# Norms by a logarithm and an exponential of one table set, read by ScalarE from PSUM, and a mixer's last head handed on tile by tile

## The chip, the cores and the metric

The kernel runs on one core of one Trainium2 chip, as one program. The metric is the device time of an execution in microseconds (us); lower is better. Three runs of the kernel before took 2195.9, 2197.22 and 2197.72 us, so its median is 2197.22 us.

## The reference

One inference step of a two-layer trunk of width 1024, for 512 prompt tokens and 64 sample tokens (8 sequences of 8 tokens), all in 32-bit floats. Each layer does three steps, each on a normed copy of the stream x:

```
x += 0.5 * swiglu(rmsnorm(x, w_a))       # feed-forward of width 2816
x += mixer(rmsnorm(x, w_m))              # layer 0: mLSTM, layer 1: gated linear attention (GLA)
x += 0.5 * swiglu(rmsnorm(x, w_b))
out = rmsnorm(x, w_final)                # after both layers
rmsnorm(x, w) = x * rsqrt(mean(x*x) + 1e-6) * w
```

So there are seven norms over the stream. Each mixer has four heads of key width 128 and value width 256, and every head's output goes through an rmsnorm of its own (over its 256 values), times a gate, before the mixer's output matrix.

## The kernel before

All activations lie in SBUF feature by feature: a tile is 128 features (partitions) by 576 tokens. Every weight and activation is split into a high and a low part, and a product is three matmuls (high*high, high*low, low*high) into two PSUM banks of 288 tokens each (feature_block and split_product, L479). ScalarE writes the high parts of the weights (split, L1185), VectorE the low parts (split, L1753). The order of each engine is written out by hand, and engines meet only at semaphores.

**The stages** are listed by schedule(). A feed-forward is three groups of G (gate and up) and D (down) phases; a mixer is QK (queries, keys, gates), MIX (the heads, with values and output gates computed between their parts) and OUT. first_out is the first pair of blocks of OUT: it runs on tiles 0 to 5 (heads 0 to 2), then on tiles 6 and 7, which are the last head's, in one piece. Between the two it holds the last head's sums and its state updates (tails).

**A stream norm before.** TensorE sums the squares over the features with a matrix of ones (token_sums, L578). VectorE takes the sums out of PSUM, scales them and adds epsilon (L1958), and takes the reciprocal (L1960). ScalarE takes the square root into rstd (norm_root, L1286). The sums stand in PSUM after the first pair of matmuls of the stage that follows, and rstd is applied when the products are taken from PSUM. In mlstm_qk VectorE does norm_variance, then the weight split of pair 2, then before_conv(0) and (1), row_logits (on 4 rows) and the first convolution (taps, L2121). The last norm is done in two halves of 288 tokens (half_variance and half_root, L2594, L2595, L1668; finals, L2602), and SyncE stores each finished tile.

**A head norm before.** In GLA VectorE takes the head's sums from PSUM (variance, L2472); in mLSTM it adds another term to them as well (L2355). ScalarE takes the logarithm and the exponential of minus half of it, in place (root, L1468 and L1469). VectorE multiplies both tiles of the head by that and by the head's weight (normed, L2260), ScalarE copies the high part of both at once (high, L1474), VectorE the low part (low, L2267). For the last head, VectorE takes the first four state updates (L2252) between normed and low.

**ScalarE's tables.** A function has to be in the loaded table set. The kernel names no set; where an instruction needs another set than the one loaded, a load stands before it (ACT_TABLE_LOAD in the trace).

Of the kernel before, what the change touches and what calls it, by code (L numbers as in the profile page):

```python
# [6 lines left out]
D_MODEL = 1024  # L7
SEQ, DEC_BATCH, DEC_SEQ = 512, 8, 8
N_HEADS, DK, DV = 4, 128, 256
# [93 lines left out]
def program(nc, io):  # L103
# [4 lines left out]
    with ctx:  # L108
# [25 lines left out]
        rstd_tok = sb("rstd_tok", [P, TT])  # L134
# [129 lines left out]
        def step(i, half):  # L264
# [26 lines left out]
        xn_hi_done, sq_done, xn_ready, ssq_done, var_ready, rstd_ready = (sem(n) for n in (  # L291
            "xn_hi_done", "sq_done", "xn_ready", "ssq_done", "var_ready", "rstd_ready"))
# [180 lines left out]
        def _(pe):  # L473
# [462 lines left out]
            def first_out(ph, sums, tails):  # L936
# [4 lines left out]
                pe.wait_ge(y_lo, N_HEADS * mixer + 3)  # L941
# [210 lines left out]
            pe.wait_ge(zero_done, 1)  # L1152
# [14 lines left out]
        def _(act):  # L1167
# [145 lines left out]
            def g_phase(j, ph):  # L1313
# [10 lines left out]
                else:  # L1324
# [4 lines left out]
                    norm_root(ph["norm"])  # L1329
# [72 lines left out]
            def mlstm_qk(j, ph):  # L1402
# [4 lines left out]
                gates_copy(0)  # L1407
                split(ph, 1, 0)
                norm_root(ph["norm"])
                first_tap(0)  # L1410
                first_tap(1)
                act.wait_ge(rz_ready, 1)
# [138 lines left out]
            def decay_parts(heads):  # L1551

                for h in heads:
# [23 lines left out]
            def gla_qk(j, ph):  # L1577
                for pp in range(4):
                    split_next(j, pp // 2, pp % 2)
                    if pp == 0:  # L1580
                        gates_copy(1)
                        norm_root(ph["norm"])
# [59 lines left out]
            def last_down(j, ph):  # L1642
# [38 lines left out]
            act.wait_ge(zero_done, 1)  # L1681
# [55 lines left out]
        def _(dve):  # L1737
# [218 lines left out]
            def norm_variance():  # L1956

                own(V.tensor_scalar(T(7).rearrange("p (j n) -> p j n", j=3), ps[:, 0:3, HALF_TOK:HALF_TOK + 192],  # L1958
                                    1.0 / D_MODEL, EPS, ALU.mult, ALU.add))
                V.reciprocal(T(7), T(7)).then_inc(var_ready, 1)  # L1960

            def norm_rstd(n):

                norm_variance()
                dve.wait_ge(rstd_ready, n + 1)

# [18 lines left out]
            def g_phase(j, ph):  # L1985
# [7 lines left out]
                else:  # L1993
                    for m, sums in enumerate((0, None, 1, 2, 3)):
# [9 lines left out]
                        if m == 0:  # L2004
                            norm_rstd(ph["norm"])
# [121 lines left out]
            def mlstm_qk(j, ph):  # L2127
# [4 lines left out]
                norm_variance()  # L2132
                split(ph, 1, 0)
# [4 lines left out]
                row_logits()  # L2138
                taps(0)
# [18 lines left out]
            def gla_qk(j, ph):  # L2158
                for pp in range(4):
                    split_next(j, pp // 2, pp % 2)  # L2160
                    dve.wait_ge(pe_done, ph["base"] + pp + 1)
                    if pp == 0:
                        norm_rstd(ph["norm"])
# [91 lines left out]
            def normed(mixer, h):  # L2255

                dve.wait_ge(hr_ready, N_HEADS * mixer + h + 1)
                for a in range(2):
                    m = 2 * h + a
                    ins = V.scalar_tensor_tensor(T(7 + a), T(7 + a), head_w[:, mixer, m:m + 1], T(9),  # L2260
                                                 ALU.mult, ALU.mult)
                ins.then_inc(y_ready, 1)

            def low(mixer, h):

                dve.wait_ge(y_hi, N_HEADS * mixer + h + 1)
# [460 lines left out]
```

## Time and profile before

| | |
|---|---|
| median of 3 runs | 2197.22 us (2195.9 to 2197.72) |
| the profiled execution | span 2198.8 us from its first instruction to its last; the page gives no other time for it |
| TensorE (PE) busy | 2160.5 us, 98% of the span |
| VectorE (DVE) busy | 1555.5 us, 71% |
| ScalarE (ACT) busy | 951.1 us, 43% |
| GpSimd (POOL) busy | 45.7 us, 2% |
| chain that ended last | PE 91%, DVE 5%, ACT 2% |
| DMA engines | 28.1% of 16 engines' span |

A busy share is an average; the time is read from the places where PE waits, and from what follows the last matmul. In the rows below a bracket at the end of a timeline row is the idle time of that engine just before it, and what ended it.

### The profile page before, as it was taken

To read this page: it belongs to the slowest core of one execution; us is meant where nothing else is said; L and a number is where in the kernel's file an instruction comes from. 1 tells how busy PE (TensorE), PEld (TensorE's weight loads), DVE (VectorE), ACT (ScalarE), POOL (GpSimd) and SP (SyncE) were. 2 spreads that over 40 slices of the span, in tenths; PEclk is the share of its full clock that TensorE was granted. 3 is DMA by queue.
4 is the path that set the end of the run, shared out by engine and by line. 5 is a ranking of instruction groups with operands and counts; after the bars stand their busy time and mean duration, and the time that the engine had idled before them with its cause. 6 is when DMAs were issued, how large, how long until landed. Compare 5 with 4: busy or idle time off the path is not lost.

```text
span 2198.8 us, 40702 instructions
## 1 busy us (share of the span) xinstructions
PE 2160.5 (98%) x16360; PEld 2137.4 (97%) x16360; DVE 1555.5 (71%) x2379; ACT 951.1 (43%) x1495; POOL 45.7 (2%) x50
## 2 busy tenths in 40 slices
PE   7999999999999999999999999999999999999997
PEld 7999999999999999999999999999999899999997
DVE  6898657685555798848679984863776457988485
ACT  5435435454433444515445452544322434445252
POOL 0000000001100000000000000000011100000000
PEclk9999999999999999999999999999999999999999
DMA  5222322224332232222323232232122222223222
GB/s 186 68 88 95 115 67 86 96 82 137 99 118 85 68 102 82 95 87 89 104 70 94 86 96 96 82 101 94 44 96 84 97 77 84 90 87 104 77 86 73
DMA packets 72578, 201.58 MB, mean 92 GB/s; under 512 B 7268, under 2 KB 26980, under 8 KB 72448
## 3 DMA queue, kind: packets, MB, share of 16 engines
q1 hardware_dynamic: 72448, 199.80, 28.1%
q8 instruction: 88, 1.44, 0.3%
q14 instruction: 42, 0.34, 0.1%
HBM read 187.82 MB, written 11.95 MB: 91 GB/s over the span
## 4 chain that ended last, share of the span: by engine, by line
PE 91%; DVE 5%; ACT 2%; issue 1%; DMA 0%; POOL 0%; SPq 0%; DVEq 0%; POOLq 0%
PE ps L479 48%; PE ps L536 32%; PE ps L753 4%; PE ps L608 1%; DVE w_lo L1768 1%; PE ps L784 1%; PE ps L773 1%; PE ps L787 0%; DVE w_lo L1753 0%; PE ps L803 0%; PE ps L617 0%; PE ps L796 0%; PE ps L631 0%; PE ps L797 0%; DMA x<-in_x 0%
## 5 line engine op out<-in xcount | busy, mean ns | idle before, releaser
L479 PE MATMUL ps<-h_lo,w_hi 128*128 128x288 f32 x1616 | 347.0, 294 | 4.1 <-DVE h_hi L2267 4.1
L479 PE MATMUL ps<-h_hi,w_hi 128*128 128x288 f32 x1616 | 346.5, 294 | 0.7 <-DVE w_lo L1753 0.7
L536 PE MATMUL ps<-th_hi,w_hi 128*128 128x288 f32 x1088 | 320.2, 294 | 2.4 <-ACT scratch L1219 2.4
L536 PE MATMUL ps<-th_lo,w_hi 128*128 128x288 f32 x1088 | 320.9, 295 | 0.0
L536 PE MATMUL ps<-th_hi,w_lo 128*128 128x288 f32 x1088 | 319.8, 294 | 0.0
L479 PE MATMUL ps<-h_hi,w_lo 128*128 128x288 f32 x1360 | 290.2, 292 | 0.0
L479 PE MATMUL ps<-xn_hi,w_hi 128*128 128x288 f32 x1152 | 257.2, 300 | 11.6 <-DVE w_lo L1753 8.9
L479 PEld LDWEIGHTS ps<-h_lo,w_hi 128*128 128x128 f32 x1616 | 259.9, 188 | 4.8 <-DVE h_hi L2267 4.5
L479 PEld LDWEIGHTS ps<-h_hi,w_hi 128*128 128x128 f32 x1616 | 259.9, 188 | 1.0 <-DVE w_lo L1753 0.9
L1753 DVE TENSOR_TENSOR w_lo<-raw,w_hi 128x1024 fp32r<-128x1024 f32 x196 | 232.2, 1221 | 36.9 <-ACT w_hi L1185 35.1
L479 PE MATMUL ps<-xn_hi,w_lo 128*128 128x288 f32 x1152 | 251.9, 296 | 0.0
L479 PE MATMUL ps<-xn_lo,w_hi 128*128 128x288 f32 x1152 | 251.7, 296 | 0.0
L1768 DVE TENSOR_TENSOR w_lo<-scratch,w_hi 128x512 fp32r<-128x512 f32 x272 | 181.8, 690 | 84.8 <-ACT w_hi L1200 84.4
L1185 ACT ACTIVATE w_hi<-raw 128x1024 fp32r<-128x1024 f32 x196 | 195.8, 1047 | 105.2 <-PE ps L479 80.5
L536 PE MATMUL ps<-xn_hi,w_lo 128*128 128x288 f32 x816 | 240.4, 295 | 0.0
L536 PE MATMUL ps<-xn_hi,w_hi 128*128 128x288 f32 x816 | 239.9, 294 | 0.0
L536 PE MATMUL ps<-xn_lo,w_hi 128*128 128x288 f32 x816 | 239.9, 294 | 0.0
L479 PEld LDWEIGHTS ps<-h_hi,w_lo 128*128 128x128 f32 x1360 | 217.5, 187 | 0.0
L536 PEld LDWEIGHTS ps<-th_hi,w_hi 128*128 128x128 f32 x1088 | 204.8, 188 | 3.7 <-issue 3.2
L479 PEld LDWEIGHTS ps<-xn_hi,w_hi 128*128 128x128 f32 x1152 | 187.7, 190 | 19.9 <-issue 17.5
L2019 DVE SCALAR_TENSOR_TENSOR x<-ps,x 128x1152 f32<-128x1152 f32 x52 | 70.5, 1356 | 191.9 <-PE ps L479 191.9
L536 PEld LDWEIGHTS ps<-th_hi,w_lo 128*128 128x128 f32 x1088 | 204.4, 188 | 0.0
(288 smaller groups left out, 4119.7 us busy)
## 6 DMA issues: line engine op xcount, KB each, us to landing
raw<-in_w_gate SPq DMA_DIRECT2D x88, 512.0 KB, 3.4
raw<-in_w_up SPq DMA_DIRECT2D x88, 512.0 KB, 4.2
raw<-in_w_down SPq DMA_DIRECT2D x64, 512.0 KB, 3.6
raw<-in_w_mix SPq DMA_DIRECT2D x64, 512.0 KB, 4.2
raw<-in_w_down SPq DMA_DIRECT2D x32, 384.0 KB, 3.2
state_s<-in_state_c SPq DMA_DIRECT2D x4, 1024.0 KB, 7.5
out_c_s<-state_s SPq DMA_DIRECT2D x4, 1024.0 KB, 4.6
state_s<-in_state_g SPq DMA_DIRECT2D x4, 1024.0 KB, 6.1
```

Source lines behind the costliest of these rows:

```text
L479: ins = nc.tensor.matmul(o, a, b[:, c] if c is not None else b, start=first and j == 0, stop=last and j == 2)
L536: ins = nc.tensor.matmul(ps[:, bank, FIRST], left, b_, start=first and k == 0 and j == 0, stop=k == KT_X // 2 - 1 and j == 2, skip_group_c ...
L608: ins = nc.tensor.matmul(ps[:, bank, c * P:(c + 1) * P], left[:, ts], right[:, ts], start=True, stop=True)
L753: ins = nc.tensor.matmul(out, a[:, k, xs], b[:, 2 * half:2 * half + 2, ws], start=k == 0 and j == 0, stop=k == KT_X - 1 and j == 2)
L773: ins = nc.tensor.matmul(ps[:, 4 + c // 2, (c % 2) * DV:(c % 2 + 1) * DV], k_tok[:, c, :], v_tok[:, 1 + c, h * DV:(h + 1) * DV], start=Tru ...
L784: ins = nc.tensor.matmul(out, v_tok[:, 1 + c, vs], att(mixer, h)[:, c * P:(c + 1) * P], start=True, stop=c == 0)
L1185: nc.scalar.activation(w_hi[:, slot, :], raw[:, slot, :], ACT.Copy).then_inc(hi_done, 1)
L1753: V.tensor_tensor(w_lo[:, slot, :], raw[:, slot, :], w_hi[:, slot, :].bitcast(f32), ALU.subtract).then_inc(lo_done, 1)
L1768: return V.tensor_tensor(by_tile(unit(w_lo, half, u)), src, by_tile(unit(w_hi, half, u)).bitcast(f32), ALU.subtract)
L2019: ins = V.scalar_tensor_tensor(xs, ps[:, b:b + 4, 0:HALF_TOK], scale, xs, ALU.mult, ALU.add)
```

## The change

Each stream norm and each GLA head norm is now done by ScalarE alone: a logarithm that reads the sums from PSUM, with the scale and epsilon (a column in SBUF, written by GpSimd at the start) as its scale and bias, and an exponential of minus half. VectorE's variance and reciprocal are gone. The table set that holds both functions is loaded by name ahead of the wait. In mlstm_qk ScalarE does the norm ahead of a weight split, and VectorE does its split of pair 2 after row_logits. The last head of each mixer is copied, split and multiplied tile by tile, and VectorE's low parts come ahead of the state updates.

```diff
-        rstd_tok = sb("rstd_tok", [P, TT])
+        rstd_eps = sb("rstd_eps", [P, TT + 1])
+        rstd_tok, eps = rstd_eps[:, 0:TT], rstd_eps[:, TT:TT + 1]
...
                 tails()
-                pe.wait_ge(y_lo, N_HEADS * mixer + 4)
-                feature_block(0, 0, range(6, 8), Y, KT_X)
-                feature_block(1, 2, range(6, 8), Y, KT_X).then_inc(pe_done, 1)
+                for k in (6, 7):
+                    pe.wait_ge(y_lo, y + k - 5)
+                    feature_block(0, 0, (k,), Y, KT_X)
+                    ins = feature_block(1, 2, (k,), Y, KT_X)
+                ins.then_inc(pe_done, 1)
...
-            def norm_root(n):
-                act.wait_ge(var_ready, n + 1)
-                nc.scalar.activation(rstd[:, :], T(7), ACT.Sqrt).then_inc(rstd_ready, 1)
+            def log_exp_table():
+
+                nc.scalar.preload_act_table_set("natural_log_exp_and_others")
+
+            def norm_root(ph):
+
+                log_exp_table()
+                act.wait_ge(pe_done, ph["base"] + 1)
+                own(nc.scalar.activation(T(7).rearrange("p (j n) -> p j n", j=3), ps[:, 0:3, HALF_TOK:HALF_TOK + 192],
+                                         ACT.Ln, bias=eps, scale=1.0 / D_MODEL))
+                nc.scalar.activation(rstd[:, :], T(7), ACT.Exp, scale=-0.5).then_inc(rstd_ready, 1)
...
                 gates_copy(0)
+                norm_root(ph)
                 split(ph, 1, 0)
-                norm_root(ph["norm"])
                 first_tap(0)
                 first_tap(1)
+                log_exp_table()
...
             def root(mixer, h):
-                act.wait_ge(hvar_ready, N_HEADS * mixer + h + 1)
-                own(nc.scalar.activation(T(9), T(9), ACT.Ln))
+                log_exp_table()
+                if mixer == 0:
+                    act.wait_ge(hvar_ready, h + 1)
+                    own(nc.scalar.activation(T(9), T(9), ACT.Ln))
+                else:
+                    bank = (4, 4, 6, 6)[h]
+                    act.wait_ge(hsum_done, N_HEADS + h + 1)
+                    nc.scalar.activation(cut2(T(9)), ps[:, bank:bank + 2, 0:HALF_TOK], ACT.Ln, bias=eps,
+                                         scale=1.0 / DV).then_inc(hvar_ready, 1)
+                    act.wait_ge(hvar_ready, N_HEADS + h + 1)
                 nc.scalar.activation(T(9), T(9), ACT.Exp, scale=-0.5).then_inc(hr_ready, 1)
...
             def high(mixer, h):
-                act.wait_ge(y_ready, N_HEADS * mixer + h + 1)
-                nc.scalar.activation(y_hi_of(h), T2(7), ACT.Copy).then_inc(y_hi, 1)
+                u = N_HEADS * mixer + h
+                if h < 3:
+                    act.wait_ge(y_ready, 2 * u + 2)
+                    nc.scalar.activation(y_hi_of(h), T2(7), ACT.Copy).then_inc(y_hi, 2)
+                else:
+                    for a in range(2):
+                        act.wait_ge(y_ready, 2 * u + a + 1)
+                        nc.scalar.activation(y_hi_of(h)[:, a, :], T(7 + a), ACT.Copy).then_inc(y_hi, 1)
...
             def decay_parts(heads):
+                log_exp_table()
...
                 def half_root(c):
-                    act.wait_ge(var_ready, N_NORMS + c)
-                    nc.scalar.activation(half_of(rstd[:, :], c), half_of(T(7), c), ACT.Sqrt).then_inc(rstd_ready, 1)
+                    t = half_of(T(7), c)
+                    log_exp_table()
+                    act.wait_ge(fsum_done, c + 1)
+                    own(nc.scalar.activation(t, ps[:, 6 + c, 0:HALF_TOK], ACT.Ln, bias=eps, scale=1.0 / D_MODEL))
+                    nc.scalar.activation(half_of(rstd[:, :], c), t, ACT.Exp, scale=-0.5).then_inc(rstd_ready, 1)
...
             G.memset(vs_lo[SAMPLE:P, :].bitcast(f32), 0.0).then_inc(zero_done, 1)
+            pool.wait_ge(zero_done, 1)
+            G.memset(eps, EPS).then_inc(zero_done, 1)
...
                 dve.wait_ge(pe_done, base + 1)
-                norm_variance()
-                split(ph, 1, 0)
                 dve.wait_ge(rstd_ready, ph["norm"] + 1)
                 V.memset(conv_buf[:, :, CONV_P:CONV_P + TAIL], 0.0)
                 before_conv(0)
                 before_conv(1)
                 row_logits()
+                split(ph, 1, 0)
                 taps(0)
...
                 normed(0, 3)
+                low(0, 3)
                 take_sample_updates(0, 3, 0, 4)
-                low(0, 3)
                 take_sample_updates(0, 3, 1, 6)
```

The two last lines are the same in the GLA mixer. VectorE's low follows high (both tiles at once for heads 0 to 2, one by one for head 3), and normed signals after each tile. The initial waits of TensorE and ScalarE on zero_done go from 1 to 2. norm_variance, norm_rstd, half_variance and GLA's variance are removed with their calls.

## Rows read from the trace of the kernel before

**Rows 1.** The waits, whole kernel: who waits <- for whom: us, times, longest.

```profile
PE ps L479 <- DVE h_hi L2267: 4.1, 2, 2.1
...
PE ps L1118 <- DVE scratch L2588: 3.7, 1, 3.7
...
PE ps L608 <- DVE bc L2453: 2.2, 1, 2.2
...
PE ps L803 <- POOL scratch L1733: 1.7, 4, 1.1
...
PE ps L773 <- DVE k_tok L2460: 0.8, 1, 0.8
...
PE ps L818 <- DVE conv_buf L2113: 0.8, 1, 0.8
...
PE ps L753 <- DVE v_tok L2208: 0.4, 1, 0.4
```

**Rows 2.** The timeline of PE behind the wait for the mLSTM's last head.

```profile
656.20 0.68 PE L479 MATMUL ps<-h_lo,w_lo 128*128 128x288 f32 x2
656.68 0.68 PE L479 MATMUL ps<-h_lo,w_hi 128*128 128x288 f32 x2
...
659.36 0.42 PE L479 MATMUL ps<-h_lo,w_hi 128*128 128x288 f32 x2
659.62 0.43 PE L479 MATMUL ps<-h_hi,w_hi 128*128 128x288 f32 x2
```

**Rows 3.** Stretches: us, busy of PE, PEld, DVE, ACT, POOL; then PEclk.

```profile
654.50:660.00 5.50, 5.45 (x29) 5.45 (x30) 2.01 (x5) 0.00 (x0) 0.00 (x0) 0.69 0.55 186
...
1636.00:1642.00 6.00, 6.00 (x42) 6.00 (x41) 5.38 (x7) 1.81 (x2) 2.41 (x3) 0.77 0.00 0
1710.00:1714.00 4.00, 3.35 (x22) 3.14 (x23) 0.81 (x2) 1.68 (x3) 0.59 (x1) 1.00 0.53 185
...
1748.00:1752.00 4.00, 3.90 (x18) 3.90 (x19) 1.61 (x5) 0.00 (x0) 0.00 (x0) 0.58 0.36 121
```

**Rows 4.** ACT by line and operation: busy us, mean ns, idle before.

```profile
L1274 ACT ACTIVATE xn_hi<-x,norm_w 128x576 fp32r<-128x576 f32 x48 | 34.7, 771 | 135.2 <-DVE x L2019 131.9 <-DMA x<-in_x 3.2
...
L1469 ACT ACT_TABLE_LOAD x8 | 10.3, 1283 | 0.1
```

**Rows 5.** The timeline of mlstm_qk, from the sums on.

```profile
428.55 3.75 DVE L1960 RECIPROCAL scratch<-scratch 128x576 f32<-128x576 f32 x1
...
432.34 0.69 ACT L1286 ACTIVATE rstd<-scratch 128x576 f32<-128x576 f32 x1 [1.27 <-DVE scratch L1960]
...
439.37 2.58 DVE L2121 SCALAR_TENSOR_TENSOR og<-conv_buf,conv_w,og 128x600 f32<-128x600 f32 x3
```

**Rows 6.** The timeline of DVE at the end of mlstm_qk.

```profile
470.55 0.45 DVE L2113 TENSOR_TENSOR conv_buf<-ps,rstd 128x288 f32<-128x288 f32 x1
```

**Rows 7.** The timeline of the last head of the mLSTM mixer.

```profile
647.59 1.28 ACT L1469 ACT_TABLE_LOAD   x1
...
649.60 1.55 DVE L2260 SCALAR_TENSOR_TENSOR scratch<-scratch,head_w 128x576 f32<-128x576 f32 x2 [2.75 <-ACT scratch L1469]
...
651.57 1.66 DVE L2252 SCALAR_TENSOR_TENSOR state_s<-state_s,decays,ps 128x256 f32<-128x256 f32 x4 [0.42 <-PE ps L797]
```

**Rows 8.** The timeline of DVE in the GLA mixer, heads 0 and 2.

```profile
1627.91 0.76 DVE L2472 TENSOR_SCALAR scratch<-ps 128x576 f32<-128x576 f32 x1 [1.30 <-PE ps L803]
1631.42 1.55 DVE L2260 SCALAR_TENSOR_TENSOR scratch<-scratch,head_w 128x576 f32<-128x576 f32 x2 [2.75 <-ACT scratch L1469]
...
1716.38 2.36 DVE L1753 TENSOR_TENSOR w_lo<-raw,w_hi 128x1024 fp32r<-128x1024 f32 x2 [3.70 <-ACT w_hi L1185]
```

**Rows 9.** The timeline of the end, from the last sum on.

```profile
2190.13 1.95 DVE L2595 RECIPROCAL scratch<-scratch 128x288 f32<-128x288 f32 x1
2192.12 0.44 ACT L1668 ACTIVATE rstd<-scratch 128x288 f32<-128x288 f32 x1 [5.19 <-DVE scratch L2595]
2192.59 3.52 DVE L2602 SCALAR_TENSOR_TENSOR x<-x,norm_w,rstd 128x288 f32<-128x288 f32 x8 [0.51 <-ACT rstd L1668]
```

More of the change, by code:

```diff
@@ L289, in program @@
             "even_ready", "u_sum", "u_hi_done", "u_lo_done", "gate_ready", "up_ready"))
-        xn_hi_done, sq_done, xn_ready, ssq_done, var_ready, rstd_ready = (sem(n) for n in (
-            "xn_hi_done", "sq_done", "xn_ready", "ssq_done", "var_ready", "rstd_ready"))
+        xn_hi_done, sq_done, xn_ready, ssq_done, rstd_ready = (sem(n) for n in (
+            "xn_hi_done", "sq_done", "xn_ready", "ssq_done", "rstd_ready"))
         pre_ready, tap_done, conv_ready, tail_done, silu_qk, og_done, gate_hi_done, gate_lo_done = (
@@ L940, in first_out @@
                 pe.wait_ge(psum_free, pair)
-                pe.wait_ge(y_lo, N_HEADS * mixer + 3)
+                y = 2 * (N_HEADS * mixer + 3)
+                pe.wait_ge(y_lo, y)
                 pe.wait_ge(lo_done, 2 * pair + 1)
@@ L1150, in last_down @@
                 sums(1)
-            pe.wait_ge(zero_done, 1)
+            pe.wait_ge(zero_done, 2)
             for ph in PHASES:
@@ L1407, in mlstm_qk @@
                 gates_copy(0)
+                norm_root(ph)
                 split(ph, 1, 0)
-                norm_root(ph["norm"])
                 first_tap(0)
                 first_tap(1)
+                log_exp_table()
                 act.wait_ge(rz_ready, 1)
@@ L1581, in gla_qk @@
                         gates_copy(1)
-                        norm_root(ph["norm"])
+                        norm_root(ph)
                     if pp == 2:
@@ L1679, in last_down @@
                 half_root(1)
-            act.wait_ge(zero_done, 1)
+            act.wait_ge(zero_done, 2)
             nc.scalar.activation(rstd[SAMPLE:P, 0:1], vs_lo[SAMPLE:P, 0:1].bitcast(f32), ACT.Copy)
@@ L1954, in add_squares @@
                     V.tensor_tensor(T(5), T(5), T(6), ALU.add).then_inc(ssq_done, 1)
[L1956 to L1962, printed above, removed]
-                norm_variance()
-                dve.wait_ge(rstd_ready, n + 1)
             def evac_g(ph, i, half):
@@ L2004, in g_phase @@
                         if m == 0:
-                            norm_rstd(ph["norm"])
+                            dve.wait_ge(rstd_ready, ph["norm"] + 1)
                         evac_g(ph, i, half)
@@ L2162, in gla_qk @@
                     if pp == 0:
-                        norm_rstd(ph["norm"])
+                        dve.wait_ge(rstd_ready, ph["norm"] + 1)
                         dve.wait_ge(gates_copied, 2)
@@ L2259, in normed @@
                     m = 2 * h + a
-                    ins = V.scalar_tensor_tensor(T(7 + a), T(7 + a), head_w[:, mixer, m:m + 1], T(9),
-                                                 ALU.mult, ALU.mult)
-                ins.then_inc(y_ready, 1)
+                    V.scalar_tensor_tensor(T(7 + a), T(7 + a), head_w[:, mixer, m:m + 1], T(9),
+                                           ALU.mult, ALU.mult).then_inc(y_ready, 1)
             def low(mixer, h):
-                dve.wait_ge(y_hi, N_HEADS * mixer + h + 1)
-                V.tensor_tensor(y_lo_of(h), T2(7), y_hi_of(h).bitcast(f32), ALU.subtract).then_inc(y_lo, 1)
+                u = N_HEADS * mixer + h
+                if h < 3:
+                    dve.wait_ge(y_hi, 2 * u + 2)
+                    V.tensor_tensor(y_lo_of(h), T2(7), y_hi_of(h).bitcast(f32), ALU.subtract).then_inc(y_lo, 2)
+                else:
+                    for a in range(2):
+                        dve.wait_ge(y_hi, 2 * u + a + 1)
+                        V.tensor_tensor(y_lo_of(h)[:, a, :], T(7 + a), y_hi_of(h)[:, a, :].bitcast(f32),
+                                        ALU.subtract).then_inc(y_lo, 1)
             def mlstm_mix(j, ph):
@@ L2467, in take_updates @@
                     prompt_states(1, h).then_inc(states_ready, 1)
-                def variance(h, bank):
-                    dve.wait_ge(hsum_done, N_HEADS + h + 1)
-                    V.tensor_scalar(cut2(T(9)), ps[:, bank:bank + 2, 0:HALF_TOK], 1.0 / DV, EPS, ALU.mult, ALU.add)\
-                        .then_inc(hvar_ready, 1)
                 split_at(1)
@@ L2506, in gla_mix @@
                     take_prompt(1, h), take_level(h + 2, at + 5)
-                    variance(h, 4)
                     if h == 0:
@@ L2528, in gla_mix @@
                 take_v(ph, 3, 2)
-                variance(2, 6)
                 split_at(8)
@@ L2538, in gla_mix @@
                 take_prompt(1, 3)
-                variance(3, 6)
                 split_at(9)
                 normed(1, 3)
+                low(1, 3)
                 take_sample_updates(1, 3, 0, 4)
-                low(1, 3)
                 take_sample_updates(1, 3, 1, 6)
@@ L2588, in half_sum @@
                         V.tensor_tensor(t, t, half_of(T(6), c), ALU.add).then_inc(ssq_done, 1)
-                def half_variance(c):
-                    t = half_of(T(7), c)
-                    dve.wait_ge(fsum_done, c + 1)
-                    own(V.tensor_scalar(t, ps[:, 6 + c, 0:HALF_TOK], 1.0 / D_MODEL, EPS, ALU.mult, ALU.add))
-                    V.reciprocal(t, t).then_inc(var_ready, 1)
                 def finals(c):
@@ L2619, in last_down @@
                 half_sum(7)
-                half_variance(1)
                 finals(1)
```

2 lines of the change are left out of this document (removed).

## Prediction

> **What bounds the kernel now.** The page's busy shares come first: PE works 98% of the span and ScalarE 43%, so an instruction taken off VectorE or ScalarE is worth only what PE waited for it. The waits of PE [rows 1] give the places. From them the timeline of each place gives the chain that ended the wait: the end of mlstm_qk [rows 6], the last head of each mixer [rows 7], GLA heads 0 to 2 [rows 8], and the end of the kernel [rows 9], where PE is done and nothing covers the norm. The last view is the clock: the stretch behind each wait of two us [rows 2, 3].
>
> That view changes the size of the sum. Behind the 2.1 us wait of the mLSTM's last head, pairs of matmuls start 0.48 us apart; a little later they start 0.26 to 0.27 us apart [rows 2]. The granted clock of those 5.5 us is 0.69, a mean of the levels 2.4 and 1.2 GHz; behind the two other waits of two us it is 0.77 and 0.58 [rows 3]. Behind the 1.1 us wait for GpSimd it is 1.00 [rows 1, 3]. So a wait of two us costs its own length and a slow stretch: seven pairs by 0.21 us, 1.5 us [rows 2]. The clock gives 5.5 x 0.31 = 1.7, 6 x 0.23 = 1.4 and 4 x 0.42 = 1.7 us for the three [rows 3]. I take 1.5 each. The 3.7 us wait at the end [rows 1] goes by squares and additions that stay.
>
> **The change part by part.** All times are of the profiled execution.
>
> *Price of the new norm.* No row has a logarithm that reads PSUM with a column as its bias. The nearest is a copy of 576 elements scaled by a column, 0.77 us [rows 4]; the square root of 576 without one takes 0.69 us [rows 5]. Between these ends I take 0.77. For 288 elements: 0.44 without [rows 9], 0.52 with the same surcharge. The exponential is 0.69 or 0.44. Between dependent instructions of one engine I take 0.03 us. The logarithm thus replaces VectorE's 0.76 us step [rows 8] one for one; what goes from a chain is one signal between engines, and the table load between logarithm and exponential, 1.28 us [rows 4, 7], or the reciprocal, 3.75 and 1.95 us [rows 5, 9].
>
> *Stream norms before feed-forwards and gla_qk* (five of the seven). rstd comes some 3 us earlier; PE does not wait there before, so zero. The load stood ahead of the wait before too. If VectorE's head start reached the waits for ScalarE at the first scaled pairs it would gain up to 0.7 us at each of three; VectorE waits for PE in between, so I count zero.
>
> *mlstm_qk.* The sums are out at about 427.8 (0.76 us ahead of the reciprocal [rows 5, 8]). rstd before: 432.34 + 0.69 = 433.0. After: 427.8 + 0.77 + 0.03 + 0.69 = 429.3. VectorE had 439.37 - 432.30 = 7.1 us of work between the reciprocal's end and the first convolution [rows 5] (split of pair 2, before_conv, row_logits); all of it stays, in another order, and now starts at 429.3, so the convolution starts at 436.4, 3.0 us earlier. The split now ends there: pair 1 keeps PE busy for 96 matmuls of 0.133 us, from 427.4 to 440.2 [rows 2], so pair 2's weights have 3.8 us to spare. Queued behind it are only the convolution and one reload of a weight buffer by SyncE, used more than 20 us later. ScalarE's split of pair 2 starts 1.5 us later, covered by the same 3.8 us. The second load by name, ahead of Exp, replaces one that stood there; the one between Exp and Ln goes. Behind it VectorE and ScalarE are a chain to the last before_conv, which ended at 471.0 [rows 6], and PE waited 0.8 us for it [rows 1]. It can't start before pair 3 is done (427.4 + 3 x 12.8 = 465.8) and takes 1.8 us: 467.7 at the earliest, 468.0 by the lead. The wait goes: **0.8 us** (bounds 0.5 and 0.8).
>
> *Last head, both mixers.* mLSTM: Exp starts where its load stood, 647.6 instead of 648.9; normed starts at 648.3 instead of 649.6 [rows 7], and its first tile is out 0.8 us later. ScalarE's halves (0.69) end at 649.8 and 650.6, VectorE's (0.76) at 650.6 and 651.4. PE ends its state updates at 654.55 - 2.06 = 652.5 and finds both; the wait goes. What is late next is state_ready: VectorE's updates still start at 651.57 [rows 7], since PE's update products end the wait for them, and take 2 x 1.66: 654.9. PE asks for it at 652.5 + 24 x 0.133 = 655.7, 0.8 us later. GLA: without VectorE's variance ahead of its split the chain has over 1 us more. Two waits of 4.1 us in all [rows 1] and two slow stretches: **4.1 + 3.0 us**.
>
> *GLA heads 0 to 2.* Head 0: normed started at 1631.42, with sums out at 1627.9 [rows 8]. After: 1627.9 + 0.77 + 0.03 + 0.69 + 0.03 = 1629.4, 2.0 us earlier; take_level behind it too, so the wait of 2.2 shrinks to 0.2. **2.0 + 1.5 us**, since a wait of 0.2 is far under the 1.1 that left the clock alone (bound: 2.0 if it doesn't). Head 1: v_tok waits behind normed, its **0.4 us** go. Head 2: w_lo at 1716.38 had waited 3.70 us for a ScalarE split behind root [rows 8]; 2.0 us earlier, the 0.8 us of k_tok go: **0.8 us**. The waits for GpSimd (1.7 us) start from PE and stay.
>
> *mLSTM heads 0 to 2*: PE waits for neither root nor normed, zero. *decay_parts*: fewer loads, PE has no wait there, zero. *The start*: GpSimd's second fill lies beside the 7 us load of x, zero.
>
> *The end.* The last sum is out at 2189.6. Before: 0.46 + 1.95 + 0.44 and signals, first product at 2192.59 [rows 9]. After: 0.52 + 0.03 + 0.44 + 0.03 = 1.0, product at 2190.7. The load by name stands behind the last square, beside VectorE's two additions and the sum. **1.9 us** (bounds 1.7 and 2.1). Stores follow their products as before.
>
> **Sum:** 0.8 + 7.1 + 3.5 + 0.4 + 0.8 + 1.9 = 14.5 us. The span would go from 2198.8 to 2184.3 us; it lies 1.6 us over the median, which is within what runs differ, so I take the gain off the median: 2197.2 - 14.5 = 2182.7 us.
>
> A rule that speaks against it: by the Trainium skill (ScalarE: Activation LUTs, What ACT_TABLE_LOAD costs) a switch of sets costs a load of about 1283 ns and a drain of about 1380 ns, 2.66 us. The trace agrees on the load, 1283 ns, and disagrees on the rest: normed starts 2.01 us after the load does [rows 7], and load and exponential fill 1.97 of them, so there is no room for a drain. By the page head 0's last 0.2 us would go too (14.7 us), and the load by name at the end would be over only as the last sum comes.
>
> **The rivals.**
>
> *A, forecast: waits and slow stretches go.* 2182.7 us.
>
> *B, the named set isn't used.* If Ln and Exp still get loads of their own, the exponential waits 1.3 us as before. Then head 0 keeps a wait of 1.5 us and the end gains 0.6 instead of 1.9; the last heads hold, by tiles. 14.5 - 1.3 - 1.3 = 11.9, or 10.4 if a wait of 1.5 us still drops the clock: 2185.3 to 2186.8. For it: all eight roots have a load before both functions [rows 4, 7]. Against: those loads follow from no set being named.
>
> *C, the clock falls all the same.* Slow stretches may hang on the light work around a wait (transposes, small products), not on the wait. Then only the idle time goes, 10 us: 2187.2. For it: the mixers' stretches hold many short instructions. Against: 1.1 us in the same mix left 1.00 [rows 3].
>
> *D, PE finds the next late thing.* At the mixers' ends state_ready has 0.8 us to spare; GLA's levels follow normed at once. If each of the three long waits keeps 1 us, the gain is 11.5 or less: 2185.7 and up, 2190 if the clock falls too.
>
> *E, slower.* The loads by name change what is known to be loaded where the loops of the feed-forwards begin. If the Silu of each of the 56 scaled pairs in them got a load of 1.28 us, that is up to 72 us. It decides once more than (14.5 + 4.4)/56 = 0.34 us of each isn't covered; ScalarE is 43% busy, so most would be. Fully bare: 2254 us; at half, 2219. Against: each stream norm is followed by a plain Silu ahead of the loops.
>
> **How the numbers follow.** A 0.68, B 0.07, C 0.08, D 0.12, E 0.02; 0.03 for no gain at all. A alone is 2181 to 2184.5, by its bounds and 0.9 us of spread between runs. B, C and D reach 2190; the range goes to 2188.0 and to 2180.0 below, should feed-forward waits fall too. The bound of 0.2% is 4.4 us, about what a measurement tells from no change: faster means under 2192.8. A to D all lie there: faster 0.94, same 0.04, slower 0.02.
>
> **What would show it.** Waits of PE for h_hi, bc, k_tok and conv_buf gone, bc at most 0.3; granted clock 1.00 behind the mixers' last heads (C: about 0.7); no load between Ln and Exp (B); first final product 1.0 us after the last sum; update products and state_ready ahead of PE (D); no loads at L1254 or L1257 (E). It is wrong if the mixers' waits go and the span falls by less than 10 us.

## The result, and the profile after

| | median of runs, us | lowest to highest | runs |
|---|---|---|---|
| before, beside it | 2196.56 | 2195.17 to 2197.72 | 4 |
| after | 2179.57 | 2178.8 to 2181.09 | 4 |

The ratio is 0.992, 95% interval 0.9906 to 0.9935: 17.0 us faster. Forecast were 2182.7 us and 14.5 us; the time fell 0.4 us under the range. Over all comparisons of this study before has 2197.4 us (76 runs, 2194.1 to 2201.3) and after 2180.2 us (14 runs, 2178.8 to 2181.5), 17.2 us apart.

The page of after, its head: PE's busy time fell too, from 2160.5 to 2149.7 us, with the same 16,360 matmuls.

```profile
span 2176.8 us, 40698 instructions
PE 2149.7 (99%) x16360; PEld 2127.9 (98%) x16360; DVE 1521.4 (70%) x2361; ACT 942.6 (43%) x1495; POOL 46.9 (2%) x51
```

The waits of PE in after (what waited, for whom: us in total, times, longest), to be read against [rows 1]:

```profile
PE ps L1122 <- DVE scratch L2606: 3.7, 1, 3.7
PE ps L537 <- ACT scratch L1223: 2.6, 4, 0.7
PE ps L804 <- POOL scratch L1766: 1.7, 4, 1.1
PE ps L609 <- DVE bc L2480: 0.2, 1, 0.2
```

The waits for h_hi, conv_buf, k_tok and v_tok are gone, and bc has 0.2 left, as forecast. The stretches that answer to [rows 3] ("granted clock" is the third number from the right; behind the mLSTM's last head, GLA head 0, the wait for GpSimd, GLA's last head) now all run at a granted clock of 1.00:

```profile
645.00:651.00 6.00, 6.00 (x48) 6.00 (x47) 4.32 (x9) 0.71 (x2) 0.00 (x0) 1.00 0.35 116
1622.00:1628.00 6.00, 6.00 (x52) 6.00 (x53) 5.10 (x10) 2.28 (x3) 5.09 (x4) 1.00 0.00 0
1696.00:1700.00 4.00, 3.98 (x26) 3.77 (x27) 0.27 (x1) 2.67 (x4) 0.00 (x0) 1.00 0.38 131
1735.00:1741.00 6.00, 6.00 (x48) 6.00 (x47) 3.91 (x4) 4.38 (x5) 0.00 (x0) 1.00 0.39 125
```

ScalarE at the mLSTM's last head (the timeline: start, us, line, operation), against [rows 7]: the load lies ahead, and the copies to the high part go tile by tile.

```profile
637.92 1.28 ACT L1290 ACT_TABLE_LOAD   x1
640.05 0.69 ACT L1483 ACTIVATE scratch<-scratch 128x576 f32<-128x576 f32 x1 [0.84 <-DVE scratch L2382]
640.77 0.69 ACT L1490 ACTIVATE scratch<-scratch 128x576 f32<-128x576 f32 x1
642.34 1.42 ACT L1501 ACTIVATE h_lo<-scratch 128x576 fp32r<-128x576 f32 x2 [0.89 <-DVE scratch L2281]
```

VectorE there: low parts first, updates behind them.

```profile
641.49 1.55 DVE L2281 SCALAR_TENSOR_TENSOR scratch<-scratch,head_w 128x576 f32<-128x576 f32 x2 [1.47 <-ACT scratch L1490]
643.06 1.49 DVE L2293 TENSOR_TENSOR h_hi<-scratch,h_lo 128x576 fp32r<-128x576 f32 x2
644.74 3.22 DVE L2273 SCALAR_TENSOR_TENSOR state_s<-state_s,decays,ps 128x256 f32<-128x256 f32 x8 [0.20 <-PE ps L798]
```

PE asked for the first tile's low part at 645.50; both were there at 644.55. The new norm itself, ScalarE at the end of the kernel, against [rows 9]: last sum out at 2169.56, first final product at 2170.61, 1.05 us as against 2.99.

```profile
2167.49 1.28 ACT L1290 ACT_TABLE_LOAD   x1
2169.60 0.50 ACT L1698 ACTIVATE scratch<-ps,rstd_eps 128x288 f32<-128x288 f32 x1 [0.83 <-PE ps L1122]
2170.14 0.44 ACT L1699 ACTIVATE rstd<-scratch 128x288 f32<-128x288 f32 x1
```

Laid beside each other matmul by matmul, the two profiled executions differ by 22.0 us, 5 more than the medians: 4.5 us before the first mixer begins, where the forecast had put zero, 2.3 at the end of mlstm_qk, 3.8 at each mixer's last head, 3.5, 0.6 and 1.1 at GLA heads 0 to 2, and 2.5 at the end. Five of these places hold a slow stretch in before (a short time at half the clock, about 1.5 us each), and none does in after. At the end 0.6 us come from the two matmuls of the last sum, which ran slow in before and not in after. PE in before, then in after:

```profile
2188.27 1.33 PE L1118 MATMUL ps<-scratch,cst 128*128 128x288 f32 x2 [3.67 <-DVE scratch L2588]
```

```profile
2168.81 0.75 PE L1122 MATMUL ps<-scratch,cst 128*128 128x288 f32 x2 [3.67 <-DVE scratch L2606]
```

### The profile page after: what moved, and what is told of

The parts are those of the page before. It is cut to its first block, busy times and chain, and to the rows that moved or that the text cites. A ratio compares the mean times of both kernels' runs of the same rounds, so it can differ in the third digit from the quotient of the medians.

```text
span 2176.8 us, 40698 instructions
## 1 busy us (share of the span) xinstructions
PE 2149.7 (99%) x16360; PEld 2127.9 (98%) x16360; DVE 1521.4 (70%) x2361; ACT 942.6 (43%) x1495; POOL 46.9 (2%) x51
## 4 chain that ended last, share of the span: by engine, by line
PE 95%; DVE 3%; ACT 1%; issue 1%; DMA 0%; POOL 0%; SPq 0%; DVEq 0%; POOLq 0%
PE ps L480 51%; PE ps L537 33%; PE ps L754 5%; PE ps L609 1%; PE ps L785 1%; PE ps L774 1%; DVE w_lo L1801 1%; PE ps L788 0%; PE ps L804 0%; PE ps L618 0%; PE ps L797 0%; PE ps L798 0%; PE ps L632 0%; DMA x<-in_x 0%; DVE x L2613 0%
## 5 line engine op out<-in xcount | busy, mean ns | idle before, releaser
L537 PE MATMUL ps<-th_hi,w_hi 128*128 128x288 f32 x1088 | 320.1, 294 | 2.6 <-ACT scratch L1223 2.6
L537 PE MATMUL ps<-th_lo,w_hi 128*128 128x288 f32 x1088 | 320.9, 295 | 0.0
L537 PE MATMUL ps<-th_hi,w_lo 128*128 128x288 f32 x1088 | 319.8, 294 | 0.0
L537 PE MATMUL ps<-xn_hi,w_lo 128*128 128x288 f32 x816 | 240.4, 295 | 0.0
L537 PE MATMUL ps<-xn_hi,w_hi 128*128 128x288 f32 x816 | 239.9, 294 | 0.0
L537 PE MATMUL ps<-xn_lo,w_hi 128*128 128x288 f32 x816 | 239.9, 294 | 0.0
L537 PEld LDWEIGHTS ps<-th_hi,w_hi 128*128 128x128 f32 x1088 | 204.8, 188 | 4.0 <-issue 3.4
L537 PEld LDWEIGHTS ps<-th_hi,w_lo 128*128 128x128 f32 x1088 | 204.4, 188 | 0.0
L537 PEld LDWEIGHTS ps<-th_lo,w_hi 128*128 128x128 f32 x1088 | 204.2, 188 | 0.0
```

The lines of the kernel that those rows point to most:

```text
L537: ins = nc.tensor.matmul(ps[:, bank, FIRST], left, b_, start=first and k == 0 and j == 0, stop=k == KT_X // 2 - 1 and j == 2, skip_group_c ...
```

## The experiments

In the text, "off before" is the distance from the 2197.4 us of all runs of before, "over after" that from the 2180.2 us of after; where it matters the ratio's figure stands beside it.

| kernel | median, us | runs | ratio to before, 95% interval |
|---|---|---|---|
| before_again | 2197.5 | 11 | 1.0003 (0.9994 to 1.0012) |
| only_qk | 2195.7 | 11 | 0.9992 (0.9983 to 1.0001) |
| only_handoff | 2192.1 | 11 | 0.9975 (0.9966 to 0.9984) |
| only_first | 2193.5 | 11 | 0.9985 (0.9976 to 0.9994) |
| only_gla | 2193.5 | 11 | 0.9977 (0.9968 to 0.9986) |
| only_low | 2193.5 | 11 | 0.9986 (0.9977 to 0.9995) |
| after_again, after_3 | 2179.6, 2181.1 | 5, 5 | 0.9923, 0.9927 |
| after_unnamed | 2184.2 | 5 | 0.9944 (0.9931 to 0.9958) |
| after_old_end | 2183.6 | 5 | 0.9939 (0.9925 to 0.9953) |
| after_stop | 2182.6 | 5 | 0.993 (0.9917 to 0.9944) |
| after_delay | 2181.0 | 5 | 0.9926 (0.9912 to 0.9939) |
| after_whole | 2180.1 | 5 | 0.9923 (0.991 to 0.9937) |
| after_finals, _2, _3 | 2179.6, 2179.5, 2178.4 | 5, 5, 5 | 0.9922, 0.9917, 0.9916 |

**The same two kernels again.**

> The kernel before, unchanged, with a second profile. Theory of the stall: its first trace holds an instruction stall of 1.9 us at 38.9 us and a slow stretch behind it that most executions don't have; then the new span is 2194 to 2195 us, and the place is gone. Rival: the stall belongs to the kernel; then the span is 2198 to 2199 us again. The timed ratio is 1.000 in both.

> The changed kernel, unchanged, as the base of the comparisons. All theories: 17 us under the kernel before (ratio 0.992), span 2177 to 2178 us.

The times repeat. The traces don't: before_again has all waits of before to 0.2 us, and yet its last sum comes 4.9 us sooner. Its clock differs. Behind the 0.8 us wait in mlstm_qk, the mLSTM's last head, GLA head 0 and GLA's last head it was (the view of stretches; granted clock third from the right):

```profile
471.20:477.20 6.00, 6.00 (x52) 5.96 (x53) 5.03 (x12) 4.06 (x6) 0.00 (x0) 1.00 0.50 152
653.10:659.10 6.00, 6.00 (x45) 6.00 (x46) 3.10 (x6) 1.16 (x2) 0.00 (x0) 1.00 0.61 200
1631.50:1637.50 6.00, 6.00 (x38) 6.00 (x39) 5.41 (x8) 0.67 (x3) 3.35 (x4) 0.72 0.00 0
1745.20:1751.20 6.00, 5.96 (x44) 5.96 (x45) 3.09 (x6) 1.06 (x2) 0.00 (x0) 1.00 0.58 193
```

Three of the first trace's four slow stretches at these places are missing, and the last sum's two matmuls take 0.75 us and not 1.33: these make up the 4.9 us to 0.2. The stop of 1.9 us at 38.9 is there again, with a slow stretch behind it, so the stop belongs to the kernel, against the first theory. So the same wait has a slow stretch behind it in one execution and none in the next, and one trace doesn't tell its price.

**Parts of the change alone.** only_qk takes mlstm_qk's norm and order; only_handoff the tile-by-tile hand-over and VectorE's low part ahead of the updates, with the old norms:

```diff
 # only_qk, ScalarE and VectorE in mlstm_qk
+                norm_log_exp(ph)
                 split(ph, 1, 0)
-                norm_root(ph["norm"])
...
-                norm_variance()
-                split(ph, 1, 0)
...
                 row_logits()
+                split(ph, 1, 0)
 # only_handoff
                 normed(0, 3)
+                low(0, 3)
                 take_sample_updates(0, 3, 0, 4)
-                low(0, 3)
```

> The kernel before with the mlstm_qk part of the change alone (norm by Ln and Exp from PSUM, its place ahead of the split, VectorE's split behind row_logits). Clock theory: the 0.8 us wait ahead of gate_columns also set off a slow stretch of 1.5 us, so both go: 2.3 us faster than before, granted clock 1.00 behind gate_columns. Forecast as made: only the wait goes: 0.8 us faster. Rival, nothing: the chain moves its end elsewhere, 0.

> The kernel before with the hand-off alone (last head tile by tile in normed, high, low and the products, low ahead of the state updates); variance, root and all norms as before. By the steps of the forecast the second tile of the mLSTM's last head is out at 652.65 against 652.5 for PE, GLA's is earlier, so both waits go without the new norms: 4.1 + 3 to 3.4 = 7.1 to 7.5 us faster, and a wait of at most 0.2 is left. Rival, the norms made the room: with the old root a wait of 0.8 to 1.3 us stays at each, 2 to 5 us faster.

only_qk is 1.7 us off before (the ratio's interval reaches from 0.2 us slower to 3.7 us faster): its wait is gone, worth 0.8 in the trace. only_handoff is 5.3 us off, against 7.1 to 7.5 expected: the waits of 2.06 us at both last heads went with the old norms (0.2 is left at the second tile, as expected), so 3.9 us of waits. That the rest is the clock's is argued from the counts further down, not shown by this run. In both the first feed-forward still stops, at 38.9 and 39.1.

**The first norm alone.** In before PE stops in the first feed-forward. PE, then VectorE, in before:

```profile
38.61 0.29 PE L479 MATMUL ps<-xn_hi,w_lo 128*128 128x288 f32 x1
40.80 0.50 PE L479 MATMUL ps<-xn_hi,w_hi 128*128 128x288 f32 x2 [1.90 <-issue]
```

```profile
30.44 3.75 DVE L1960 RECIPROCAL scratch<-scratch 128x576 f32<-128x576 f32 x1
38.53 0.76 DVE L1982 TENSOR_TENSOR h_lo<-scratch,h_hi 128x576 fp32r<-128x576 f32 x1 [0.76 <-ACT h_hi L1296]
39.48 2.36 DVE L1753 TENSOR_TENSOR w_lo<-raw,w_hi 128x1024 fp32r<-128x1024 f32 x2 [0.19 <-ACT w_hi L1185]
```

The profile names "issue", but the first of the two splits ended at 39.48 + 1.18 = 40.66, and PE went on at 40.80. only_first changes this one norm in before:

```diff
             def norm_root(n):
+                if n == 0:
+                    nc.scalar.preload_act_table_set("natural_log_exp_and_others")
+                    act.wait_ge(pe_done, 1)
+                    own(nc.scalar.activation(T(7)..., ps[:, 0:3, ...], ACT.Ln, bias=eps, scale=1.0 / D_MODEL))
+                    nc.scalar.activation(rstd[:, :], T(7), ACT.Exp, scale=-0.5).then_inc(rstd_ready, 1)
+                    return
```

> Before, with one norm changed: the first one, ahead of the first feed-forward, is now a logarithm read from PSUM and an exponential of ScalarE (no variance, reciprocal and square root for it); the other norms are as before. Theory 1 (my forecast's zero for this norm was wrong): in the first feed-forward VectorE's split of the third pair's weights stood behind this norm, at 39.48, and PE's stop of 1.9 us at 38.9, which the profile puts down to issue, was a wait for it. Then the stop goes in this kernel, the clock stays at 1.00 behind it, and the time falls by 1.9 us, and by up to 1.5 more where a slow stretch would have followed: 2194.1 to 2195.6. Theory 2 (the stop is PE's own, by the place of its instructions, and the other edits of the whole change move it away): the stop of 1.9 us stays at about 39 and the time is that of before, 2197.5.

3.9 us off before, 3.3 by the ratio (1.3 to 5.3). The split comes at 35.46 and PE doesn't stop (VectorE, then the stretch, in only_first):

```profile
35.46 2.37 DVE L1763 TENSOR_TENSOR w_lo<-raw,w_hi 128x1024 fp32r<-128x1024 f32 x2 [0.19 <-ACT w_hi L1186]
```

```profile
38.60:46.00 7.40, 7.40 (x59) 7.40 (x58) 5.94 (x8) 3.94 (x5) 0.00 (x0) 1.00 0.38 138
```

The counter-test puts a reciprocal that nobody reads in the place of the old one in after:

```diff
                         if m == 0:
                             dve.wait_ge(rstd_ready, ph["norm"] + 1)
+                            if ph["norm"] == 0:
+                                V.reciprocal(T(7), T(7))
```

> After, with one reciprocal of 576 elements more on VectorE, into a buffer that nobody reads, between the first stream norm and the first products of the first feed-forward (3.75 us). Theory 1 (the stop of 1.9 us at 38.9 in before was PE waiting for the weight split queued behind this norm): a stop of 1.7 to 1.9 us comes back at the same place, and the time rises by 1.7 to 3.4 us, as a slow stretch follows in some executions: 2181.3 to 2183.0. Theory 2 (issue): no stop, 2179.6.

2.4 us over after, and the stop is back, with the same 0.14 us between the end of the first split (39.30 + 1.18 = 40.48) and PE. It is 1.13 us long and not 1.9, since PE was 0.6 us later in that execution from its first matmuls on (it stopped at 39.49 and not at 38.90) and the split ended 0.18 us sooner. VectorE, then PE, in after_stop:

```profile
39.30 2.36 DVE L1786 TENSOR_TENSOR w_lo<-raw,w_hi 128x1024 fp32r<-128x1024 f32 x2 [0.19 <-ACT w_hi L1189]
```

```profile
40.62 0.49 PE L480 MATMUL ps<-xn_hi,w_hi 128*128 128x288 f32 x2 [1.13 <-issue]
```

Both directions show it: the stop was a wait for a split queued behind the norm. There is a second effect. From there until about 77 us, in the same feed-forward and at a granted clock of 1.00, pairs of the same matmuls start 0.26 us apart in after, and 0.26 or 0.27, mostly 0.27, where PE had stopped. PE in after, then in after_stop:

```profile
60.10 0.42 PE L480 MATMUL ps<-xn_hi,w_lo 128*128 128x288 f32 x2
60.36 0.42 PE L480 MATMUL ps<-xn_hi,w_hi 128*128 128x288 f32 x2
60.62 0.42 PE L480 MATMUL ps<-xn_lo,w_hi 128*128 128x288 f32 x2
```

```profile
60.14 0.43 PE L480 MATMUL ps<-xn_lo,w_hi 128*128 128x288 f32 x2
60.41 0.42 PE L480 MATMUL ps<-xn_hi,w_lo 128*128 128x288 f32 x2
60.67 0.43 PE L480 MATMUL ps<-xn_hi,w_hi 128*128 128x288 f32 x2
```

Over many rows that is 130.0 ns and 133.4 ns for each matmul, in all 18 profiles (11 without the stop, 7 with it). From 41 to 77 us it makes 36 x 3.4/133.4 = 0.9 us. Why the pace differs isn't shown. The stop and the reciprocal that delays VectorE always come together here, so no run tells which of the two it hangs on.

**GLA's norms alone**, in before:

```diff
-                act.wait_ge(hvar_ready, N_HEADS * mixer + h + 1)
-                own(nc.scalar.activation(T(9), T(9), ACT.Ln))
+                # mixer 1
+                nc.scalar.preload_act_table_set("natural_log_exp_and_others")
+                act.wait_ge(hsum_done, N_HEADS + h + 1)
+                nc.scalar.activation(cut2(T(9)), ps[:, bank:bank + 2, 0:HALF_TOK], ACT.Ln, bias=eps, ...)
```

> Before, with the head norms of the GLA mixer changed alone: logarithm read from PSUM by ScalarE, set loaded by name, no variance by VectorE; the last heads are still handed on whole. Theory 1 (these norms end the waits of heads 0 to 2): waits of 2.0, 0.35 and 0.8 us go, 3.15 us, and the slow stretch behind head 0, which came in all five profiles that have the wait of 2.2 us, goes too, 1.5 us; the last head's wait shrinks from 2.06 to about 0.2 to 0.8 us, since its chain loses VectorE's variance and a table load (1.3 to 1.9 us). Together 6 to 8 us: 2189.5 to 2191.5. Theory 2 (slow stretches belong to the light work there, not to the wait): 4.5 to 5 us, 2192.5 to 2193.

3.9 us off before by the medians, 5.1 by the ratio, against 6 to 8 expected. The waits of heads 0 to 2 went (0.2 us is left at head 0), and with them the slow stretch behind head 0; the last head's did not shrink at all, against my expectation (PE, then VectorE, in only_gla):

```profile
1739.90 0.54 PE L480 MATMUL ps<-h_lo,w_hi 128*128 128x288 f32 x2 [2.06 <-DVE h_hi L2278]
```

```profile
1732.70 1.54 DVE L2271 SCALAR_TENSOR_TENSOR scratch<-scratch,head_w 128x576 f32<-128x576 f32 x2 [1.15 <-ACT scratch L1478]
1736.92 1.66 DVE L2263 SCALAR_TENSOR_TENSOR state_s<-state_s,bc,ps 128x256 f32<-128x256 f32 x4 [2.68 <-PE ps L798]
1738.50 1.35 DVE L2278 TENSOR_TENSOR h_hi<-scratch,h_lo 128x1152 fp32r<-128x1152 f32 x1
```

VectorE had normed this head from 1732.70 on, but its low part stood behind four updates, which wait for PE. The wait was VectorE's order, so its length was the same whatever the norm took. only_low changes that order alone, in before; after_whole keeps it and takes the tiles out of after:

```diff
 # only_low, both mixers
                 normed(0, 3)
+                low(0, 3)
                 take_sample_updates(0, 3, 0, 4)
-                low(0, 3)
```

> Before, with VectorE's low part of the last head put ahead of its first half of the state updates, in both mixers; norms and the whole-head hand-over as before. Theory 1 (the order alone ends the waits): in the mLSTM the head is normed at 649.6 to 651.0, copied by ScalarE for 1.2 us and subtracted for 1.4: PE goes on at about 653.8 instead of 654.55, a wait of 1.3 us instead of 2.06, and the same in the GLA mixer; 1.5 us faster in all, and slow stretches as before: 2196.0. Theory 2 (tiles are what counts): the wait for the products of the low part stays near 2.06, no gain, 2197.6.

> After, with the last head of each mixer copied, split and handed on whole (y_ready, y_hi and y_lo count heads), low part still ahead of the updates, new norms. Theory 1 (the tiles matter only while the norm is late): the mLSTM's head is normed from 641.5 on, whole at 642.9, copied by 644.1, subtracted by 645.5, and PE needs it at about 645.7: no wait or 0.2 us, and the time is that of after, 2179.6. Theory 2 (the tiles are needed): waits of 0.5 to 1 us at each of the two places, 2180.6 to 2181.6, up to 3 us more if slow stretches follow.

only_low leaves waits of 1.30 and 1.05 us, 1.8 us less in all, and none of the two is followed by a slow stretch; it is 3.9 us off before, 3.1 by the ratio, against 1.5 expected. The mLSTM's, PE in only_low:

```profile
652.17 0.53 PE L479 MATMUL ps<-h_lo,w_hi 128*128 128x288 f32 x2 [1.30 <-DVE h_hi L2267]
```

after_whole is as fast as after within what five runs can tell (2180.1 against 2180.2), and its trace lists no wait at either place. At the mLSTM's last head its matmuls go on 0.3 us later than in after, at the GLA's at the same point. So with the norm early, low parts first is nearly enough, and the tiles are worth 0.3 us in the trace, too little for the time to show.

**Taking the name away, the old end, a delay.** after_unnamed drops both-function loads by name, after_old_end has the old final norm, after_delay a fill and a reciprocal of 400 elements ahead of mlstm_qk's last two tiles.

```diff
 # after_unnamed
             def log_exp_table():
-                nc.scalar.preload_act_table_set("natural_log_exp_and_others")
+                return
 # after_delay, VectorE
+                own(V.memset(v_tok[:, 3, 0:400], 1.0))
+                V.reciprocal(v_tok[:, 3, 0:400], v_tok[:, 3, 0:400])
                 dve.wait_ge(pe_done, base + 4)
                 before_conv(6)
```

> After, without the loads by name (the sets are loaded where the functions ask for them). Theory 1 (the load by name takes 1.28 us out of a chain only where PE waits for it): GLA head 0 keeps a wait of about 1.5 us, and the end is 1.3 us longer (a load between logarithm and exponential); the last heads and mlstm_qk hold. 2.6 us slower than after, 4.1 if a slow stretch follows head 0's wait: 2182.2 to 2183.7. Theory 2 (the sets asked for by the two functions are the same without a name): as after, 2179.6.

4.0 us over after, though no slow stretch is in its trace; 2.6 were expected without one, 4.1 with one. Head 0 waits 1.46 us, and the chain of the norm has a load between logarithm and exponential, here and at the end (ScalarE, head 0, in after_unnamed):

```profile
1618.35 0.74 ACT L1487 ACTIVATE scratch<-ps,rstd_eps 128x576 f32<-128x576 f32 x1 [1.54 <-PE ps L804]
1619.11 1.28 ACT L1490 ACT_TABLE_LOAD   x1
1620.40 0.69 ACT L1490 ACTIVATE scratch<-scratch 128x576 f32<-128x576 f32 x1
```

The logarithm ends at 1619.09 and the exponential starts 1.31 us later, the load and 0.03 us. Matmul by matmul against after, this trace loses 1.3 us at head 0, but also 0.4 at the mLSTM's last head (a wait of 0.2 for the second tile), which I had expected to hold, and 0.3 at GLA head 2; at the end it loses the 1.3 us of the load and 0.6 in a slow last sum.

> After, with the final norm as before (variance and reciprocal by VectorE, square root by ScalarE). Theory 1 (at the end nothing covers the norm): 1.9 us slower than after, 2181.5, and the first final product 3.0 us after the last sum instead of 1.05. Theory 2 (the trace's difference there was in part the clock of the sum's matmuls, not the norm): still 1.9 in the chain, but up to 2.5 in the time, 2182.1.

3.4 us over after by the medians, 2.7 by the means; in its trace the first final product comes 2.99 us after the last sum, as in before, 1.94 more than in after. Its runs fall into two groups, 2181.7 and 2183.6 to 2184.0; the profiled one (2183.6) has a slow stretch at 469 to 473 and the slow last sum (1.33 us). So the 1.94 us are shown in the chain, and the time doesn't tell the two expectations apart.

> After, with a fill and a reciprocal of 400 elements (about 3 us) on VectorE ahead of the last two tiles of mlstm_qk's convolution, into a part of v_tok that is overwritten later: PE's wait of about 0.8 us before the light products of the gates comes back. Profiles so far show a slow stretch behind these products in 3 of 4 that have the wait, and in 2 of 6 that don't. Theory 1 (a wait costs its length): 0.8 us slower than after, 2180.4. Theory 2 (it also makes a slow stretch of 1.5 us likelier): up to 2.3 us slower, 2181.9, and the granted clock is under 0.8 in the 6 us behind it.

0.8 us over after: a wait of 0.68 us came back. Its five runs lie from 2179.6 to 2184.0, so the time alone doesn't decide; its trace has a slow stretch behind the wait, as theory 2 has it. after_3 shows why that proves little: PE waits for nobody there, and the stretch is slow all the same.

```profile
469.00:475.00 6.00, 6.00 (x41) 6.00 (x41) 5.07 (x13) 3.83 (x8) 0.00 (x0) 0.74 0.21 78
```

**Slow stretches in the 18 profiles**, counted place by place. There are 24, all alike: the granted clock is 0.5, the level of 1.2 GHz, for 3.41 us, and the matmuls behind come 1.5 us later for it.

| place | wait | slow with it | slow without it |
|---|---|---|---|
| first feed-forward | 1.9 to 2.1 | 4 of 6 | 0 of 11 |
| mlstm_qk, products of the gates | 0.7 to 0.8 | 4 of 7 | 6 of 11 |
| mLSTM, last head | 2.06 | 1 of 5 | 0 of 12 |
| GLA, head 0 | 2.2 | 6 of 6 | 0 of 11 |
| GLA, last head | 2.06 | 3 of 5 | 0 of 12 |
| any of these but mlstm_qk, cut short | 1.05 to 1.46 | 0 of 4 | |
| GLA, wait for GpSimd | 1.05 | 0 of 18 | |

The counts are small, and what decides between a slow stretch and none isn't shown. The last sum, behind the wait of 3.67 or 2.85 us at the end, has its two matmuls in 1.33 us in 8 of the 18 and in 0.75 us in 10.

**A version that beats both.** In after, VectorE was busy with the first half's eight final products until 2166.1, while PE was done at 2165.14 and the last addition waited. This parts them:

```diff
-                finals(0)
+                finals(0, range(0, 5))
                 half_add(7)
+                finals(0, range(5, 6))
                 half_sum(7)
+                finals(0, range(6, 8))
                 finals(1)
```

> After, with VectorE's eight final products of the first half parted: five ahead of the last addition of squares, one behind it, two behind the last sum's addition. In the trace of after VectorE was busy with those eight products from 2162.57 to 2166.1, while PE was done at 2165.14, so the last addition started 0.9 us late. Theory 1 (that addition is on the path of the end): 0.9 us faster than after, 2178.7, and PE's last wait 2.7 us instead of 3.7. Theory 2 (the stores of the first half, which now start later, take the place): no gain, 2179.6.

> The kernel with VectorE's final products of the first half parted (5, 1 and 2), once more, as its first runs were few and the last wait of PE was 0.8 us shorter in its trace while the time wasn't. Theory 1 (the 0.8 us are there, and were hidden by slow stretches that come and go): 2178.8. Theory 2 (another thing takes its place at the end): 2179.6.

> The changed kernel again, beside the next one on the same chip: 2179.6, with single runs between 2178.8 and 2181.5, one slow stretch of 1.5 us apart.

> The changed kernel with the final products of the first half parted, again, beside after_3. Theory 1 (the 0.8 us taken off PE's last wait are in the time): its lowest and its median lie 0.6 to 0.9 us under those of after_3. Theory 2 (another end takes their place): the same as after_3 within 0.2 us.

PE's last wait is 2.85 us in all three traces, instead of 3.67. The first two comparisons left it open whether this is in the time. Side by side on one chip it was 2178.4 (2178.3 to 2178.8) against 2181.1 us (2179.9 to 2181.3), and over all runs 2178.7 us (15) against 2180.2 (14); the means differ by 1.1 us, with a standard error of 0.34. So there is a gain, of the size of the 0.8 us that PE's last wait lost; the rest of the 2.7 us in the side-by-side comparison fits slow stretches that come and go (the profiled execution of after_3 has one, that of after_finals_3 none).

## Why the prediction was right or wrong

- **The mechanism** (waits end, the clock stays up) held, and B, D and E fell: the set loaded by name serves both functions, nothing late took a wait's place, and 44 loads stand where 54 did. B's price, 2.6 us, was low: after_unnamed is 4.0 us over after, and its trace loses 3.3 us without the slow last sum.
- **The failed step** is "*Stream norms before feed-forwards and gla_qk* ... PE does not wait there before, so zero". The row "PE ps L479 <- issue: 1.9" of the waits wasn't looked into. The first of these norms cost 1.9 us of stop and 0.2 of restart (see below), 0.9 us of pace, and 1.5 us of slow stretch in 4 of 6 executions, 1.0 on average, less 0.25 us that the next wait (L537) grew by: 3.8 us. only_first measured 3.9 by the medians and 3.3 by the ratio. The range's lower end, 2180.0, was set for "should feed-forward waits fall too", without a look at how long they were.
- **Slow stretches**: "I take 1.5 each" was mis-sized. One costs 1.5 us, but at the last heads they come in 1 of 5 and 3 of 5 profiles, which makes 1.2 us and not 3.0. At GLA head 0 the 1.5 us hold. The trace that the forecast was read from had all five at the places of the table, where the kernel has three on average. It was also further from the median than the 1.6 us said: in the later runs of before the time is 1.8 us longer than the span, so that execution took about 2200.6 us, an estimate, 3.4 over the median.
- **C** is right at one place alone: in mlstm_qk the slow stretch hangs on something other than the wait. The 0.8 us there were the right price, and the 1.5 us that the two first traces show beside them were chance.
- **Last heads**: the 4.1 us of waits went, as forecast. The reason given was only half of it: the order of low parts and updates, not the earlier norm, set the 2.06 us.
- **What a wait costs** was mis-sized too: "a wait of two us costs its own length". The list counts from the end of the last matmul, but matmuls overlap. In before_again PE starts one at 650.72 and the next at 653.06, 2.34 us later, where they had started 0.12 apart, and the next pair starts 0.37 us behind that one instead of 0.27:

```profile
650.60 0.28 PE L796 MATMUL ps<-vs_hi,k_tok_b 128*128 128x256 f32 x1
650.72 0.28 PE L797 MATMUL ps<-vs_lo,k_tok_b 128*128 128x256 f32 x1
653.06 0.53 PE L479 MATMUL ps<-h_lo,w_hi 128*128 128x288 f32 x2 [2.06 <-DVE h_hi L2267]
653.43 0.42 PE L479 MATMUL ps<-h_hi,w_hi 128*128 128x288 f32 x2
```

  A wait that ends altogether gives back about 0.2 us more than its length: matmul by matmul, and without the slow stretches, before and after part by 2.3 us at each last head, and by 0.6 and 1.05 at GLA heads 1 and 2, 0.9 us more in all than the lengths of these four waits.
- **Logarithm from PSUM**: taken at 0.77 and 0.52 us, measured 0.74 and 0.50. **The end**: 1.9 forecast, 1.94 in the chain. GLA heads 0 to 2: 2.0, 0.4 and 0.8 forecast, and their waits fell by 2.0, 0.35 and 0.8.

With the three corrections the sum is 14.5 + 3.8 - 1.8 + 0.9 = 17.4 us, against 17.0 and 17.2 measured. The two missing costs (4.7 us) and the overpriced clock (1.8 us) partly cancelled, so it is luck that the forecast was only 2.5 us off.

## What to carry to other kernels

A row of waits labelled "issue" of a us or more deserves the same look as any other: compare where PE goes on with the end of what the other engines were making for it. A wait at a hand-over can be the order of the queue behind the producer and not the producer; then a faster producer changes nothing. A wait that goes altogether gives back a little more than its listed length. And price a slow clock behind a wait from several executions, not from one.

## What the runs showed of the hardware that I had not expected

- The clock: the same wait of 2.06 us was followed by a slow stretch in 4 of 10 cases, waits of 1.9 to 2.2 us at all places in 14 of 22, waits of 1.05 to 1.46 us in 0 of 22 (all at the places of the table), and light products with no wait at all in 6 of 11. The Trainium skill (TensorE: Matmul & The Clock Gate, HAM oscillation) tells of such a fall behind each wait for DMA in a kernel whose waits were about 3 to 5 us long. Here the traces have it behind shorter waits too, and in some executions only.
- The pace: 130.0 or 133.4 ns per matmul of 288 columns at the same granted clock of 1.00, by whether PE had stopped earlier in the stage. The Trainium skill (TensorE: Matmul & The Clock Gate, Wait — 56ns, not 53.3ns?) gives the columns divided by 2.4 GHz plus about 2.5 ns, an estimate of 122.5 ns here; both rows are above it.
- A table load took 1283 ns in each of the 873 in the 18 traces, by name or not, and the function behind it starts 0.01 us later where it waits for nothing else (after_unnamed, 1619.11 + 1.28 and 1620.40).
